# Expert layer of a diffusion trunk: half of the u-products moved into a joined selection-and-gates stage and kept in DRAM

## The chip, the cores and the metric

The kernel runs on one core of one Trainium2 chip. The time is that of the device in microseconds (us). Three runs of the kernel before are shown: 3641.54, 3643.89 and 3648.51 us, median 3643.89. Engines: PE (TensorE matmuls; PEld its weight loads), DVE (VectorE), ACT (ScalarE), POOL (GpSimd), SP (the queue that issues the DMAs).

## The reference, cut to what matters

Two layers, each a token mixer and then a PEER expert mixer over N = 384 tokens of width 1024. The change is in the PEER part, which runs once per layer:

```python
def _peer(h, w_q, sub_keys, u_tab, v_tab):          # PEER_HEADS 8, PK_TOPK 16, N_KEYS 128, PK_DIM 256
    x = h.reshape(N, D)
    q = (x @ w_q).reshape(N, PEER_HEADS, 2, PK_DIM // 2)
    s = jnp.einsum("nhcd,ckd->nhck", q, sub_keys)
    s1, i1 = lax.top_k(s[:, :, 0], PK_TOPK)
    s2, i2 = lax.top_k(s[:, :, 1], PK_TOPK)
    cand_s = (s1[..., :, None] + s2[..., None, :]).reshape(N, PEER_HEADS, PK_TOPK * PK_TOPK)
    cand_i = (i1[..., :, None] * N_KEYS + i2[..., None, :]).reshape(N, PEER_HEADS, PK_TOPK * PK_TOPK)
    top_s, pos = lax.top_k(cand_s, PK_TOPK)
    idx = jnp.take_along_axis(cand_i, pos, axis=-1)
    gate = jax.nn.softmax(top_s, axis=-1)
    ...
        act = jax.nn.gelu(jnp.einsum("thkd,td->thk", u_tab[ib], xb)) * gb
        return jnp.einsum("thk,thkd->td", act, v_tab[ib])
```

There are 128 x 128 = 16384 experts; each token uses 8 x 16 of them.

## The kernel before

The kernel does not gather experts. It computes all 16384 for all tokens, in 128 blocks of 128 experts, and multiplies each activation by a gate that is zero for experts a token did not pick. Per layer `peer` runs four blocks of engine programs, each closed by a barrier:

- `transpose_modulate` turns X, modulates it into HT (fp32), and splits it into h_hi and h_lo (fp32r), so that three fp32r products stand for one fp32 product. Meanwhile SP loads the query weights.
- `peer_select`: for each of 3 token tiles, 4 groups: PE makes queries (fp32, 32 matmuls, L729) and scores (L709); DVE takes the top 16 of each row of 128 scores in two rounds of MAX8, FIND_INDEX8 and MATCH_REPLACE8 (`top16`), then the top 16 of 112 candidate pairs per head, then the digits of the positions and the key numbers (L825, L828, L829) and the softmax. `picks` transposes gates and key numbers to [keys of a token, token].
- `peer_gates`: for each token, DVE and ACT make two one-hot matrices in fp32 (first_one_hot L899, second_gated L902 and L969), PE multiplies them (L932), and ACT writes the 128 x 128 gates of the token out of PSUM (L981); SP stores groups of 32 tokens to the DRAM tensor spread_gates. In layer 0 this stage also makes the modulation rows of layer 1 (ada_w, 12 chunks of 512 columns, L939, L922).
- `peer_experts`: per block n, `hidden` (24 matmuls 128x384 into hidden_ps, L1088), GELU on ACT (L1130), gate multiply and split on DVE (act L1166, act_hi L1169, act_lo L1171), and `outs` (18 matmuls 128x512 that add to out_ps, L1104). ACT and DVE split each u and v block into high and low parts (u_hi L1118, u_lo L1151, v_hi L1124, v_lo L1156). PE's order is hidden(n+1), then the out products of block n. SP keeps double buffers of four blocks each for U and V (2 MB a load) and for the gates. The middle turns are hardware loops of 8 blocks.

Each engine runs its list of instructions strictly in the order written; semaphores (`wait_ge`, `then_inc`) order engines against each other.

Of the kernel before, what the change touches and what calls it, by code (L numbers as in the profile page):

```python
# [86 lines left out]
def build(nc, I, O):  # L87
# [25 lines left out]
    with top:  # L113
# [96 lines left out]
        def transpose_modulate(HT, l, first, split=None, ahead=()):  # L210
# [3 lines left out]
            with ExitStack() as st:  # L214
                PT = ps(st, "xt_ps", [P, 4, CH])
                PG = ps(st, "gate_ps", [P, 2, 2, CH])
                COLS = sb(st, "gate_cols", [P, KB, 2, P])
# [450 lines left out]

        def peer_select(HT, W, w_in, KEY, key_in, GI):


            with ExitStack() as st:
                NQ, NC = 2 * PH, 112
                QT = sb(st, "q_t", [P, 2, 4, P])
                S = sb(st, "scores", [P, 2, 4, N_KEYS])
                SR = sb(st, "scores_rest", [P, 4, N_KEYS])
                V = sb(st, "key_top", [P, TT, NQ, TOPK])
                IX = sb(st, "key_at", [P, TT, NQ, TOPK], U32)
                IB = sb(st, "key_at_b", [P, NQ, TOPK], BF16)
                CA = sb(st, "cand", [P, PH, NC])  # L680
                CB = sb(st, "cand_rest", [P, PH, NC])
                TV = sb(st, "top_v", [P, PH, TOPK])
                TP = sb(st, "top_at", [P, PH, TOPK], U32)
                DI = sb(st, "digits", [P, 4, PH * TOPK], U32)
                HI = sb(st, "is_rest", [P, PH * TOPK])
                DF = sb(st, "digit_diff", [P, 2, PH * TOPK])
                AB = sb(st, "digit_b", [P, 2, PH * TOPK], BF16)
                IO = sb(st, "iota_b", [P, TOPK], BF16)
                EQ = sb(st, "is_digit", [P, PH * TOPK, TOPK], BF16)
                GS = sb(st, "picked", [P, TT, 3, PH * TOPK])  # L690
                SUM = sb(st, "gate_sum", [P, PH])
                PJ = ps(st, "q_ps", [P, 2, CH])
                PS = ps(st, "score_ps", [P, 2, CH])
                PT = ps(st, "pick_ps", [P, 2, CH])
                (q_done, q_taken, s_done, s_taken, s_used, v_step, e_in, e_out, picked, turned, gi_done) = (
                    sem(st, n) for n in ("q_done", "q_taken", "s_done", "s_taken", "s_used", "v_step", "e_in", "e_out",
                                         "picked", "turned", "gi_done"))
                block = st.enter_context(nc.Block())

                NG = 4  # L700

                @block.tensor
                def _(pe):
                    def scores(g):
                        pe.wait_ge(q_taken, g + 1)
                        if g >= 2:
                            pe.wait_ge(s_taken, g - 1)
                        for i in range(4):
                            mm = pe.matmul(PS[:, g % 2, i * P:(i + 1) * P], QT[:, g % 2, i, :], KEY[:, i % 2, :], start=True, stop=True)  # L709
                        mm.then_inc(s_done, 1)  # L710

                    def picks(t):

                        pe.wait_ge(picked, t + 1)
                        if t >= 2:
                            pe.wait_ge(gi_done, t - 1)
                        for kind in range(3):
                            mm = pe.transpose(PT[:, t % 2, kind * P:(kind + 1) * P], GS[:, t, kind, :], ident)
                        mm.then_inc(turned, 1)

                    for g in range(TT * NG):
                        t, c = divmod(g, NG)
                        if t == 0:
                            pe.wait_ge(w_in[c], 16)
                        if g >= 2:
                            pe.wait_ge(q_taken, g - 1)
                        for i in range(4):
                            for k in range(KB):
                                mm = pe.matmul(PJ[:, g % 2, i * P:(i + 1) * P], W[:, c, k, i * P:(i + 1) * P],  # L729
                                               HT[:, k, t * P:(t + 1) * P], start=(k == 0), stop=(k == KB - 1))  # L730
                        mm.then_inc(q_done, 1)
                        if g == 0:
                            pe.wait_ge(key_in, 16)
                        else:
                            scores(g - 1)
                    scores(TT * NG - 1)
                    for t in range(TT):
                        picks(t)

                @block.scalar  # L740
                def _(act):
                    def scores(g):
                        act.wait_ge(s_done, g + 1)
                        if g >= 2:
                            act.wait_ge(s_used, g - 1)
                        act.activation(S[:, g % 2, :, :], PS[:, g % 2, :].rearrange("p (i k) -> p i k", i=4), ACT.Copy).then_inc(s_taken, 1)
                        if g % NG == NG - 1:
                            t = g // NG
                            act.wait_ge(e_in, t + 1)
                            act.activation(TV[:, :, :], TV[:, :, :], ACT.Exp).then_inc(e_out, 1)  # L750

                    for g in range(TT * NG):
                        act.wait_ge(q_done, g + 1)
                        if g >= 2:
                            act.wait_ge(s_done, g - 1)
                        act.activation(QT[:, g % 2, :, :], PJ[:, g % 2, :].rearrange("p (i l) -> p i l", i=4), ACT.Copy).then_inc(q_taken, 1)
                        if g:
                            scores(g - 1)
                    scores(TT * NG - 1)
                    for t in range(TT):  # L760
                        act.wait_ge(turned, t + 1)
                        act.activation(GI[:, :, t * P:(t + 1) * P], PT[:, t % 2, 0:3 * P].rearrange("p (k t) -> p k t", k=3),
                                       ACT.Copy).then_inc(gi_done, 1)
                    act.wait_ge(gi_done, TT)

                @block.vector
                def _(dve):
                    v = Steps(dve, v_step)
                    v.seq(dve.tensor_copy(IO[:, :], iota[:, 0:TOPK]))
# [19 lines left out]
                    for t in range(TT):  # L789
                        for c in range(NG):  # L790
                            g = t * NG + c
                            dve.wait_ge(s_taken, g + 1)
                            top16([(S[:, g % 2, i, :], SR[:, i, :], V[:, t, 4 * c + i, :], IX[:, t, 4 * c + i, :]) for i in range(4)])
                            dve.sem_inc(s_used, 1)
# [29 lines left out]
                        for c in range(2):  # L824
# [9 lines left out]
                                          ALU.mult).then_inc(picked, 1)  # L834
                        dve.wait_ge(picked, t + 1)

        def peer_gates(GI, WD, ada, ahead):

# [1104 lines left out]
```

## Time and profile before

| | |
|---|---|
| median of the three runs | 3643.89 us |
| profiled execution: span, first to last instruction | 3646.5 us |
| PE busy / DVE busy / ACT busy, of the span | 3253.8 (89%) / 1872.8 (51%) / 1183.3 (32%) us |
| granted TensorE clock, mean | 0.942 |
| DMA moved | 485.05 MB, mean 133 GB/s |

The profiled execution's span lies inside the spread of the runs; no other time of that execution is given. "Busy" of PE counts modelled ends of pipelined matmuls: a stage that shows PE busy all of the time is issuing matmuls all of the time. The granted clock is a share of 2.4 GHz; 0.50 is the lower level, 1.2 GHz.

### The profile page before, as it was taken

To read this page: it belongs to the slowest core of one execution; us is meant where nothing else is said; L and a number is where in the kernel's file an instruction comes from. 1 tells how busy PE (TensorE), PEld (TensorE's weight loads), DVE (VectorE), ACT (ScalarE), POOL (GpSimd) and SP (SyncE) were. 2 spreads that over 40 slices of the span, in tenths; PEclk is the share of its full clock that TensorE was granted. 3 is DMA by queue.
4 is the path that set the end of the run, shared out by engine and by line. 5 is a ranking of instruction groups with operands and counts; after the bars stand their busy time and mean duration, and the time that the engine had idled before them with its cause. 6 is when DMAs were issued, how large, how long until landed. Compare 5 with 4: busy or idle time off the path is not lost. (4 is left out here: it accounts for less than half of the span.)

```text
span 3646.5 us, 46239 instructions
## 1 busy us (share of the span) xinstructions
PE 3253.8 (89%) x17304; PEld 2795.8 (77%) x17304; DVE 1872.8 (51%) x3994; ACT 1183.3 (32%) x1817; POOL 15.6 (0%) x24
## 2 busy tenths in 40 slices
PE   8995693998999999999996888556999999999997
PEld 2795392456999999999995857545999999999996
DVE  0324669664444444444445445998444444444445
ACT  0332010675322222223332331069323333333331
POOL 0000000000000000000000000000000000000000
PEclk9996896999999999999997899789999999999998
DMA  7321020765444444443431202034544444444450
GB/s 288 128 75 70 18 95 0 277 217 223 141 153 144 164 137 152 148 164 135 150 110 70 99 12 94 1 139 184 196 141 164 150 146 141 164 146 150 141 174 19
DMA packets 135421, 485.05 MB, mean 133 GB/s; under 512 B 5856, under 2 KB 105376, under 8 KB 108448
## 3 DMA queue, kind: packets, MB, share of 16 engines
q1 hardware_dynamic: 133920, 480.55, 36.9%
q10 hardware_dynamic: 1152, 3.20, 0.2%
q8 instruction: 58, 0.95, 0.1%
q0 software_dynamic: 256, 0.07, 0.0%
q14 instruction: 35, 0.29, 0.0%
HBM read 430.18 MB, written 53.61 MB: 133 GB/s over the span
## 5 line engine op out<-in xcount | busy, mean ns | idle before, releaser
L1088 PE MATMUL hidden_ps<-h_hi,u_hi 128*128 128x384 f32 x2048 | 688.7, 336 | 17.9 <-DVE u_lo L1151 17.9
L1088 PE MATMUL hidden_ps<-h_hi,u_lo 128*128 128x384 f32 x2048 | 688.9, 336 | 0.0
L1088 PE MATMUL hidden_ps<-h_lo,u_hi 128*128 128x384 f32 x2048 | 687.4, 336 | 0.0
L1104 PE MATMUL out_ps<-v_hi,act_lo 128*128 128x512 f32 x1536 | 602.7, 392 | 0.0
L1104 PE MATMUL out_ps<-v_lo,act_hi 128*128 128x512 f32 x1536 | 602.1, 392 | 0.0
L1104 PE MATMUL out_ps<-v_hi,act_hi 128*128 128x512 f32 x1536 | 597.2, 389 | 0.0
L1156 DVE TENSOR_TENSOR v_lo<-v_slot,v_hi 128x1024 fp32r<-128x1024 f32 x256 | 313.8, 1226 | 500.9 <-ACT v_hi L1124 500.9
L1124 ACT ACTIVATE v_hi<-v_slot 128x1024 fp32r<-128x1024 f32 x256 | 271.1, 1059 | 675.9 <-PE out_ps L1104 675.9
L1166 DVE TENSOR_TENSOR act<-gelu,w_ring 128x384 f32<-128x384 f32 x256 | 143.0, 558 | 620.1 <-ACT gelu L1130 620.1
L1088 PEld LDWEIGHTS hidden_ps<-h_hi,u_hi 128*128 128x128 f32 x2048 | 385.9, 188 | 27.9 <-ACT u_hi L1118 18.1
L1088 PEld LDWEIGHTS hidden_ps<-h_lo,u_hi 128*128 128x128 f32 x2048 | 385.7, 188 | 9.8
L1130 ACT ACTIVATE gelu<-hidden_ps 128x384 f32<-128x384 f32 x256 | 126.0, 492 | 802.4 <-PE hidden_ps L1088 802.4
L1088 PEld LDWEIGHTS hidden_ps<-h_hi,u_lo 128*128 128x128 f32 x2048 | 385.4, 188 | 0.0
L1104 PEld LDWEIGHTS out_ps<-v_hi,act_lo 128*128 128x128 f32 x1536 | 288.1, 188 | 60.7
L1104 PEld LDWEIGHTS out_ps<-v_lo,act_hi 128*128 128x128 f32 x1536 | 288.1, 188 | 55.4
L1104 PEld LDWEIGHTS out_ps<-v_hi,act_hi 128*128 128x128 f32 x1536 | 288.5, 188 | 54.4
L1151 DVE TENSOR_TENSOR u_lo<-u_slot,u_hi 128x1024 fp32r<-128x1024 f32 x256 | 311.7, 1218 | 19.0 <-ACT u_hi L1118 19.0
L932 PEld LDWEIGHTS spread_ps<-second_gated,first_one_hot 128*128 128x128 f32 x1536 | 192.6, 197 | 133.4 <-issue 74.7
L1118 ACT ACTIVATE u_hi<-u_slot 128x1024 fp32r<-128x1024 f32 x256 | 269.2, 1052 | 13.1 <-PEq L841 13.1
L932 PE MATMUL spread_ps<-second_gated,first_one_hot 128*128 128x128 f32 x1536 | 226.8, 293 | 39.8 <-DVE second_gated L902 32.1
L981 ACT ACTIVATE spread<-spread_ps 128x512 f32<-128x512 f32 x192 | 216.8, 1129 | 69.7 <-PE spread_ps L932 69.6
L729 PE MATMUL q_ps<-HT,peer_wq 128*128 128x128 f32 x1536 | 183.3, 282 | 5.9 <-PEq L214 5.9
(300 smaller groups left out, 3374.9 us busy)
## 6 DMA issues: line engine op xcount, KB each, us to landing
u_slot<-in_peer_u SPq DMA_DIRECT2D x64, 2048.0 KB, 8.2
v_slot<-in_peer_v SPq DMA_DIRECT2D x64, 2048.0 KB, 8.4
ada_w_ring<-in_ada_w SPq DMA_DIRECT2D x24, 2048.0 KB, 8.8
spread_gates<-spread SPq DMA_DIRECT2D x24, 2048.0 KB, 6.3
w_ring<-spread_gates SPq DMA_DIRECT2D x64, 768.0 KB, 7.0
even_w_ring<-in_even_w SPq DMA_DIRECT2D x16, 1024.0 KB, 4.9
peer_wq<-in_peer_w_q SPq DMA_DIRECT2D x8, 2048.0 KB, 17.5
odd_w_ring<-in_odd_w SPq DMA_DIRECT2D x6, 1536.0 KB, 6.5
```

The lines of the kernel that those rows point to most:

```text
L729: mm = pe.matmul(PJ[:, g % 2, i * P:(i + 1) * P], W[:, c, k, i * P:(i + 1) * P], HT[:, k, t * P:(t + 1) * P], start=(k == 0), stop=(k == K ...
L932: mm = pe.matmul(PW[:, q % 4, k * P:(k + 1) * P], LT[:, q % RB, k, :], RT[:, q % RB, k, :], start=True, stop=True)
L981: act.activation(WS[:, g, :, 4 * k:4 * k + 4].rearrange("p j t -> p t j"), PW[:, q % 4, :].rearrange("p (t j) -> p t j", t=4), ACT.Copy).t ...
L1088: mm = pe.matmul(PH_[:, b, 0:T], u[:, b, k * P:(k + 1) * P], x[:, k, :], start=(k == 0 and n == 0), stop=(k == KB - 1 and n == 2))
L1104: mm = pe.matmul(PO[:, t, c, :], a[:, b, t * P:(t + 1) * P], x[:, b, c * CH:(c + 1) * CH], start=(first and jj == 0 and n == 0), stop=(las ...
L1118: act.activation(UH[:, jj % 2, :], U[s][:, jj % JC, :], ACT.Copy).then_inc(uh, 1)
L1124: act.activation(VH[:, jj % 2, :], V[s][:, jj % JC, :], ACT.Copy).then_inc(vh, 1)
L1130: act.activation(G[:, jj % 2, :], PH_[:, jj % 2, 0:T], ACT.Gelu_apprx_tanh).then_inc(g_done, 1)
L1151: dve.tensor_tensor(UL[:, jj % 2, :], U[jj // JC % 2][:, jj % JC, :], UH[:, jj % 2, :].bitcast(F32), ALU.subtract).then_inc(ul, 1)
L1156: dve.tensor_tensor(VL[:, jj % 2, :], V[jj // JC % 2][:, jj % JC, :], VH[:, jj % 2, :].bitcast(F32), ALU.subtract).then_inc(vl, 1)
L1166: dve.tensor_tensor(A[:, b, :].rearrange("p (g t) -> p g t", t=TG), G[:, b, :].rearrange("p (g t) -> p g t", t=TG), W[:, jj // JC, :, (jj ...
```

## The change

The peer layer is laid out anew by hand in SBUF (class `Map`), and the two middle stages become one, `peer_front`:

- 64 of the 128 `hidden` products (EARLY = 64) run in `peer_front`. ACT puts their GELU into hidden_ring, SP writes it to the DRAM tensor hidden_early, four blocks at a time.
- Queries are made 128 columns at a time for all 384 tokens, as 24 fp32r matmuls 128x384 from h_hi and h_lo, with weights that ACT and DVE split into two parts; 16 such groups. Query weights arrive in eight loads of 1 MB.
- Selection goes by half-head (16 times, each time the score rows of the three token tiles), and the digits and the softmax are done once for all tokens.
- The one-hots are bf16, 16 tokens at once, from operands stored twice side by side; the gate is split in three bf16 parts, so each token takes three bf16 matmuls in place of one fp32. DVE makes all of them; ACT no longer does.
- Layer 0's modulation rows come from 48 pieces of 4 k-tiles x 256 columns, each k-tile going to its own strip of 32 output partitions.
- `peer_experts` then does blocks 64 to 127 whole and blocks 0 to 63 with `outs` only, their activations loaded from hidden_early. All loops are unrolled.

The diff, cut to its core:

```diff
+        EARLY = 64
+        SEL_N = 2 * PH
+        TAIL_N, GATE_N, LAST_N = (9, 3, 3, 4), T // 16, 5
+        assert SEL_N + sum(TAIL_N) + GATE_N + LAST_N == EARLY
+        def hidden_products(pe, PH_, UH, UL, HH, HL, n, uh, ul, g_done, h_done):
+            pe.wait_ge(uh, n + 1)
+            pe.wait_ge(ul, n + 1)
+            if n >= 2:
+                pe.wait_ge(g_done, n - 1)
...
+        def peer_front(l, M, shared, ada):
...
+                @block.sync
+                    for n in range(EARLY):
+                        if n % 2 == 0 and n // 2 + 2 < PH:
+                            wq_load(n // 2 + 2)
+                        if n % 4 == 3:
+                            u_load((n + 1) // 4 + 1)
+                        if n % 4 == 0 and n:
+                            spill(n // 4 - 1)
...
+                @block.tensor
+                    def mod_piece(m):
+                        half, kg = divmod(m, 2)
...
+                        for i in range(4):
+                            mm = pe.matmul(PR[32 * i:32 * i + 2, half % 2, 0:256], CT[:, 4 * kg + i, :], AW[:, m % SLOTS, i, :],
+                                           start=(kg == 0), stop=(kg == 1))
+                        mm.then_inc(aw_used, 1)
+                    def gates(h):
+                        pe.wait_ge(lr_ready, h + 1)
+                        for q in range(4 * h, 4 * h + 4):
+                            if q >= 4:
+                                pe.wait_ge(w_taken, q - 3)
+                            for k in range(4):
+                                tok = 4 * (q % 4) + k
+                                for part in range(3):
+                                    mm = pe.matmul(PW[:, q % 4, k * P:(k + 1) * P], L[:, h % 2, tok, :], R[:, h % 2, part, tok, :],
+                                                   start=(part == 0), stop=(part == 2))
+                            mm.then_inc(w_done, 1)
+                    for b in range(SEL_N):
+                        query(b)
+                        if ada is not None:
+                            mod_piece(3 * b)
+                        if b:
+                            scores(b - 1)
...
+                        hidden(b)
...
+                    n = SEL_N
+                    for t, few in enumerate(TAIL_N):
+                        for _ in range(few):
+                            hidden(n)
+                            n += 1
+                        if t < TT:
...
+                            picks(t)
+                    for h in range(GATE_N):
+                        gates(h)
+                        hidden(n)
+                        n += 1
+                    for _ in range(LAST_N):
+                        hidden(n)
+                        n += 1
...
+                @block.scalar
+                    def gelu(n):
+                        act.wait_ge(h_done, n + 1)
...
+                        act.activation(HG[:, m % 2, j, :], PH_[:, n % 2, 0:T], ACT.Gelu_apprx_tanh).then_inc(g_done, 1)
+                        high_part(n + 2)
...
+                @block.vector
+                    def low_part(n):
+                        dve.wait_ge(uh, n + 1)
+                        dve.tensor_tensor(UL[:, n % 2, :], U[n // JC % 2][:, n % JC, :], UH[:, n % 2, :].bitcast(F32),
+                                          ALU.subtract).then_inc(ul, 1)
+                    def one_hots(h):
+                        if h >= 2:
+                            dve.wait_ge(w_done, 4 * (h - 2) + 4)
+                        at = slice(16 * h, 16 * h + 16)
+                        shape = [P, 16, P // 2, 2]
...
+                        v.mark(dve.tensor_tensor(pairs(RM[:, :, :]), each(I2), keys, ALU.is_equal))
+                        dve.tensor_tensor(pairs(L[:, h % 2]), each(I1), keys, ALU.is_equal)
+                        v.wait()
+                        for part, g in enumerate((G1, G2, G3)):
+                            ins = dve.tensor_tensor(pairs(R[:, h % 2, part]), pairs(RM[:, :, :]), each(g), ALU.mult)
+                        ins.then_inc(lr_ready, 1)
+                        dve.wait_ge(lr_ready, h + 1)
+                    query_low(0)
+                    query_low(1)
+                    low_part(0)
...
+                    for b in range(SEL_N):
+                        low_part(b + 1)
+                        if b + 2 < SEL_N:
+                            query_low(b + 2)
+                        if b:
+                            select_keys(b - 1)
+                            if b % 2 == 0:
+                                select_pairs(b // 2 - 1)
+                    n = SEL_N + 1
+                    low_part(n)
+                    select_keys(SEL_N - 1)
+                    low_part(n + 1)
+                    select_pairs(PH - 1)
+                    low_part(n + 2)
+                    softmax_in()
+                    digits()
+                    low_part(n + 3)
...
+                    digit_pairs()
+                    low_part(n + 4)
...
+                    softmax_out()
+                    n += 5
+                    for t in range(TT):
+                        for c in range(2):
+                            key_numbers(t, c)
+                            low_part(n)
+                            n += 1
+                            key_sums(t, c)
+                            if c == 0:
+                                low_part(n)
+                                n += 1
+                    low_part(n)
+                    for t in range(TT):
+                        split_gate(t)
+                    low_part(n + 1)
+                    n += 2
+                    one_hots(0)
+                    for h in range(GATE_N):
+                        if n < EARLY + 2:
+                            low_part(n)
+                            n += 1
+                        if h + 1 < GATE_N:
+                            one_hots(h + 1)
+                    while n < EARLY + 2:
+                        low_part(n)
+                        n += 1
...
+        def peer_experts(l, M, shared, out=None):
...
+                ORDER = [*range(EARLY // JC, CHUNKS), *range(EARLY // JC)]
...
+                    hidden(EARLY)
+                    for o in range(N_KEYS):
+                        if o + 1 < N_KEYS and BLOCKS[o + 1] >= EARLY:
+                            hidden(BLOCKS[o + 1])
+                        outs(o)
...
+                    def v_part(o):
...
+                        if o >= 2:
+                            act.wait_ge(o_done, o - 1)
+                        act.activation(VH[:, o % 2, :], V[o // JC % 2][:, o % JC, :], ACT.Copy).then_inc(vh, 1)
...
+                    v_part(0)
+                    for o in range(N_KEYS):
+                        weigh(o)
+                        if BLOCKS[o] >= EARLY and BLOCKS[o] + 2 < N_KEYS:
+                            low_part(BLOCKS[o] + 2)
+                        if o + 1 < N_KEYS:
+                            v_part(o + 1)
```

## Rows read from the trace of the kernel before

**Rows 1.** Busy time by stage, both layers; (x) counts instructions, last columns: clock, DMA.

```profile
466.40:639.00 172.60, 105.54 (x873) 104.31 (x873) 138.62 (x652) 18.23 (x35) 0.00 (x0) 0.80 0.07 30
639.00:870.50 231.50, 217.66 (x1056) 117.12 (x1056) 139.16 (x384) 159.07 (x297) 0.00 (x0) 0.94 0.63 235
870.50:1939.50 1069.00, 1065.03 (x5376) 969.92 (x5376) 491.20 (x640) 322.20 (x386) 0.00 (x0) 1.00 0.42 146
2227.30:2398.00 170.70, 103.08 (x873) 101.85 (x873) 137.76 (x648) 17.41 (x32) 0.00 (x0) 0.80 0.07 28
2398.00:2547.00 149.00, 110.81 (x768) 95.36 (x768) 137.95 (x384) 144.77 (x288) 0.00 (x0) 0.98 0.45 187
2547.00:3619.50 1072.50, 1065.22 (x5376) 969.83 (x5376) 491.20 (x640) 322.19 (x386) 0.00 (x0) 1.00 0.43 147
```

**Rows 2.** The chain that ended last, in order of time: two neighbouring expert blocks.

```profile
2568.70 4.18 PE hidden_ps L1088 x24
2577.01 4.18 PE hidden_ps L1088 x24
```

**Rows 3.** Groups by line and shape: count, busy us, mean ns, idle before.

```profile
L1151 DVE TENSOR_TENSOR u_lo<-u_slot,u_hi 128x1024 fp32r<-128x1024 f32 x256 | 311.7, 1218 | 19.0 <-ACT u_hi L1118 19.0
L828 DVE TENSOR_TENSOR is_digit<-is_digit,key_at_b 128x2048 bf16<-128x2048 bf16 x12 | 14.7, 1224 | 0.4
L825 DVE TENSOR_TENSOR is_digit<-digit_b,iota_b 128x2048 bf16<-128x2048 bf16 x12 | 27.5, 2292 | 0.4
L829 DVE TENSOR_REDUCE picked<-is_digit 128x128 f32<-128x2048 bf16 x12 | 27.4, 2286 | 0.4
```

**Rows 4.** Selection on DVE in order of time, layer 1: start us, us, instruction.

```profile
2269.15 0.87 DVE L775 MAX8 key_top<-scores 128x8 f32<-128x128 f32 x4 [2.86 <-ACT scores L746]
2274.47 0.29 DVE L797 CAST key_at_b<-key_at 128x256 bf16<-128x256 uint32 x1
2275.87 1.51 DVE L775 MAX8 top_v<-cand 128x8 f32<-128x112 f32 x8
2285.08 0.17 DVE L808 COPY gate_sum<-top_v 128x8 f32<-128x8 f32 x1
2286.82 0.42 DVE L822 TENSOR_TENSOR digit_diff<-digit_diff,is_rest 128x256 f32<-128x256 f32 x1
```

**Rows 5.** One expert block in order of time, layer 0.

```profile
1001.87 0.56 DVE L1166 TENSOR_TENSOR act<-gelu,w_ring 128x384 f32<-128x384 f32 x1 [2.39 <-ACT gelu L1130]
1003.33 1.22 DVE L1151 TENSOR_TENSOR u_lo<-u_slot,u_hi 128x1024 fp32r<-128x1024 f32 x1
1005.27 0.33 PE L1088 MATMUL hidden_ps<-h_hi,u_hi 128*128 128x384 f32 x1
1005.47 1.06 ACT L1124 ACTIVATE v_hi<-v_slot 128x1024 fp32r<-128x1024 f32 x1 [2.68 <-PE out_ps L1104]
1006.56 1.23 DVE L1156 TENSOR_TENSOR v_lo<-v_slot,v_hi 128x1024 fp32r<-128x1024 f32 x1 [2.01 <-ACT v_hi L1124]
```

**Rows 6.** Windows of 5 us: queries at full clock, columns as in Rows 1.

```profile
2240.00:2245.00 5.00, 5.00 (x48) 5.00 (x47) 0.00 (x0) 1.19 (x2) 0.00 (x0) 1.00 0.01 3
```

**Rows 7.** Modulation and gate matmuls in order of time, layer 0.

```profile
699.47 1.02 PE L939 MATMUL mod_row_ps<-ada_w_ring,cond_t 128*2 128x512 f32 x2
700.42 1.16 PE L932 MATMUL spread_ps<-second_gated,first_one_hot 128*128 128x128 f32 x8
```

**Rows 8.** Windows of 1 us around a pause of PE, selection of layer 1.

```profile
2318.00:2319.00 1.00, 0.89 (x8) 0.70 (x7) 1.00 (x10) 0.00 (x0) 0.00 (x0) 1.00 0.00 0
2322.00:2323.00 1.00, 0.00 (x0) 0.00 (x0) 0.92 (x3) 0.00 (x0) 0.00 (x0) 0.79 0.00 0
2334.00:2335.00 1.00, 0.94 (x4) 0.94 (x5) 0.93 (x4) 0.98 (x3) 0.00 (x0) 0.50 0.00 0
2338.00:2339.00 1.00, 1.00 (x7) 1.00 (x6) 0.97 (x2) 0.00 (x0) 0.00 (x0) 0.50 0.00 0
2339.00:2340.00 1.00, 1.00 (x8) 1.00 (x8) 1.00 (x1) 0.00 (x0) 0.00 (x0) 0.67 0.00 0
```

More of the change, by code:

```diff
@@ L208, in load_ahead, with transpose_modulate @@
                 sp.dma_start(to, source).then_inc(landed, 16)
[L210 removed]
+        def transpose_modulate(HT, l, first, split=None, ahead=(), COLS=None):
             with ExitStack() as st:
@@ new lines, in build @@
+        TAIL_N, GATE_N, LAST_N = (9, 3, 3, 4), T // 16, 5
[5 more added lines that the diff above has]
+                pe.wait_ge(g_done, n - 1)
+            b = n % 2
+            for k in range(KB):
+                for part, (u, x) in enumerate(((UH, HH), (UH, HL), (UL, HH))):
+                    mm = pe.matmul(PH_[:, b, 0:T], u[:, b, k * P:(k + 1) * P], x[:, k, :],
+                                   start=(k == 0 and part == 0), stop=(k == KB - 1 and part == 2))
+            mm.then_inc(h_done, 1)
@@ L702, in _, with query @@
                 @block.tensor
                 def _(pe):
[L704 to L707, printed above, removed]
-                        for i in range(4):
-                            mm = pe.matmul(PS[:, g % 2, i * P:(i + 1) * P], QT[:, g % 2, i, :], KEY[:, i % 2, :], start=True, stop=True)
-                        mm.then_inc(s_done, 1)
+                    def query(b):
+                        pe.wait_ge(qh, b + 1)
+                        pe.wait_ge(ql, b + 1)
+                        if b >= 2:
+                            pe.wait_ge(q_taken, b - 1)
+                        for k in range(KB):
+                            for part, (w, x) in enumerate(((WQH, HH), (WQH, HL), (WQL, HH))):
+                                mm = pe.matmul(PQ[:, b % 2, 0:T], w[:, b % 2, k, :], x[:, k, :],
+                                               start=(k == 0 and part == 0), stop=(k == KB - 1 and part == 2))
+                        mm.then_inc(q_done, 1)
@@ new lines, in _ @@
+                    scores(SEL_N - 1)
+                    if ada is not None:
+                        for half in range(halves_by(SEL_N - 2), HALVES):
+                            mod_turn(half)
+                    n = SEL_N
[4 more added lines that the diff above has]
+                        if t < TT:
+                            if t == 0:
+                                pe.wait_ge(s_taken, SEL_N)
+                            if t == 0 and ada is not None:
+                                pe.wait_ge(mod_made, 1)
+                            picks(t)
@@ new lines, in spread_rows @@
+                    def spread_rows(q):
+                        act.wait_ge(w_done, q + 1)
+                        g, k = divmod(q, 8)
+                        if k == 0 and g >= 2:
+                            act.wait_ge(w_out[g % 2], 16 * (g // 2))
+                        act.activation(WS[:, g % 2, :, 4 * k:4 * k + 4], PW[:, q % 4, :].rearrange("p (t j) -> p j t", t=4),
+                                       ACT.Copy).then_inc(w_taken, 1)
+                    query_high(0)
+                    query_high(1)
@@ new lines, in _ @@
+                    score_rows(SEL_N - 1)
+                    n = SEL_N
+                    for t, few in enumerate(TAIL_N):
+                        for i in range(few):
+                            gelu(n)
+                            n += 1
+                            if t == 0 and i == 4:
+                                act.wait_ge(e_in, 1)
+                                act.activation(TV[:, :, :, :], TV[:, :, :, :], ACT.Exp).then_inc(e_out, 1)
+                        if t < TT:
+                            pick_rows(t)
```

782 lines of the change are left out of this document (384 added, 398 removed).

## The prediction, made before the changed kernel was run

> **What bounds the kernel now.** I read first the busy time by stage [rows 1]. In both expert stages PE issues matmuls all the time (1065 of 1069 and 1072.5 us) and the clock is at its upper level; two neighbouring blocks start 2577.01 - 2568.70 = 8.31 us apart, of which `hidden` takes 4.18 and the out products the other 4.13 [rows 2]. So 128 blocks cost 1063 us a layer, and only fewer or cheaper matmuls shorten this stage. The two stages before it are different: in selection DVE is busy for 138 of 172.6 us and PE for 105; in the gates stage of layer 1 DVE and ACT are busy for 138 and 145 of 149 us and PE for 111 [rows 1]. PE's gaps there are what the change can fill. From the end of `transpose_modulate` to the last out product the layers take 172.6 + 231.5 + 1069.0 = 1473 and 170.7 + 149.0 + 1072.5 = 1392 us.
>
> **Expert stage after.** 64 whole blocks x 8.31 = 532 us. The 64 out-only blocks need 4.13 us of PE each, but a new ring of waits lies beside them: v_hi can start only when PE has finished the block before (it starts 0.20 us after the next products, 1005.27 to 1005.47), v_lo ends 2.5 us after that point, and DVE then makes act, act_hi and act_lo, 1.46 us from 1001.87 to 1003.33 plus about 0.1 [rows 5]: 4.1 us, as long as PE's work. I take 4.15 (bounds 4.13 and 4.4), 266 us. With 2 us to start: 799 us, where 1069 and 1072.5 stood. That is what is gained, 270 to 274 us a layer. Per four out-only blocks DMA must move 2.0 MB of V and 1.5 MB of gates and activations in 16.6 us, 220 GB/s; queues have moved 235 over a stage at a share of 0.63 [rows 1], so I cost it at nothing; were it late, PE would wait on act.
>
> **Front stage, part A: 16 rounds of query, scores, `hidden`.** PE: query 24 matmuls 128x384 like those of `hidden`, 4.18; scores 3 fp32 matmuls, which show as 6 instructions at 5 us / 47 = 0.106, 0.7 with their wait [rows 6]; `hidden` 4.18: 9.1 us. DVE: two splits of 128x1024 at 1.22 [rows 3]; `select_keys`, three of the four sets that take 5.3 us from 2269.15 to 2274.47, some 4.1; `select_pairs` of three sets every second round, from eight sets in 9.2 us, 3.8 and 0.6 for the sums, 2.2 a round [rows 4]: 8.8 us. Two engines this close never fit perfectly: 9.3 us, 149 us (bounds 145 and 158). Start-up, the first splits and a cold clock: 5 us.
>
> Layer 0 adds three modulation pieces a round: 3 x 4 matmuls with 256 columns, 24 instructions. Two of 512 columns take 0.95 us (699.47 to 700.42 [rows 7]), so 0.24 each, 5.8 us a round if they run one after another. They go to four separate strips of the array, which the rows do not show; if neighbours overlap fully, a quarter, 1.5. [...] With 0.5 for turning the rows it adds 4.1 a round, 65 us (bounds 32 and 101). The gates stage of layer 0 no longer holds that work, which is in the 231.5 us.
>
> The Trainium skill (TensorE: Matmul & The Clock Gate, Part 3) states that small matmuls in different column strips run concurrently, three of them 2.38 times as fast. Counted so for all 24, the addition would be 2.4 + 0.5 a round, 19 us less than I take. No row here shows it.
>
> **Part B: rest of the selection, to the second set of one-hots.** The DVE list: nine low parts 11; keys and pairs 4.1 + 4.4; digits, softmax and copies 8; six rounds of key numbers, where the first compare now has pairs of adjacent bf16 in each operand and should go at the 1.22 us of the multiply, not at 2.29: 6 x (1.26 + 1.26 + 2.32) + 9 low parts = 40 [rows 3]; fifteen steps of gate splitting at 0.4, 6 (128x256 takes 0.42 [rows 4]); `one_hots(0)` and `(1)` 11.8. Sum 85 us. PE has 18 products there, 75 us, and waits for DVE. Bounds 78 and 100.
>
> **Part C, the gates, decides.** Follow the three lists. PE runs gates(h), then hidden(35+h), because 16 + 19 = 35 products come first. DVE has written low parts 0 to 32 before `one_hots(0)`; its loop then gives low 33, one_hots(1), low 34, one_hots(2), low 35, one_hots(3). So hidden(35+h) needs a low part that stands behind `one_hots(h+2)`, and `one_hots(h+2)` waits on w_done until gates(h) has left the buffer. Gates(h+1) has its operands but is queued behind hidden(35+h) on PE. Nothing overlaps: gates(h), one-hots, low part, hidden, gates(h+1). One turn:
> - signal to DVE 0.2;
> - five bf16 instructions of 2048 elements, 6.1 at 1.22 [rows 3], less 0.2 where no wait lies between: 5.9;
> - low part 1.2, signal 0.1;
> - hidden 4.2 [rows 2];
> - 48 bf16 matmuls of 128 columns, not in the trace. Below: fp32r matmuls of 384 columns come every 0.174 and of 512 every 0.229, which extrapolates to 0.066, 3.2 us in all; above: an fp32 instruction of 128 columns at 0.106, 5.1 us [rows 2, 5, 6]. Taken 4.1;
> - the clock. PE stands still for 7.4 us in each turn. In the trace PE stopped at 2318.9 and the clock fell inside 2322 to 2323; work began at 2334.06 and it rose only inside 2339 to 2340, with 6 to 7 instructions a microsecond before and 11 to 12 after [rows 8, 6]. If each burst begins with about 4.5 us at 1.2 GHz, half of that is lost: 2.2 (bounds 0 and 4).
>
> P = 0.2 + 5.9 + 1.3 + 4.2 + 4.1 + 2.2 = 17.9 us (14.8 to 20.7). The ring closes 22 times: 394 us. Around it: 8 for hidden(34) and gates(0), 17 for the last two pairs, whose low parts are free, 21 for five last products, 6 for the last store and the barrier.
>
> **The Trainium skill** (VectorE: DVE Perf Modes, What auto-detection actually checks) states that two 16-bit sources run at two elements a cycle if every tensor steps by one; that the inner run is only two long here is not ruled out by it. By that rule the 1.22 holds; L828 against L825 agrees.
> The TensorE page (the same skill, Back-to-back issue gap) states about 81 ns for a bf16 pair of load and matmul at 128 columns: 3.9 us for the 48.
>
> **Sum.** Front of layer 1: 5 + 149 + 85 + 8 + 394 + 17 + 21 + 6 = 685. Layer 1: 685 + 799 = 1484, against 1392: +92. Layer 0: 1484 + 65 = 1549, against 1473: +76. Together +168 on the span of 3646.5, about 3814; the span lies 2.6 above the median of the runs, so 3811 us, 4.6% slower. PE's own work falls by little; half of `hidden` leaves a stage that ran at PE's pace for one that runs in single file.
>
> **Rivals.**
> - *The ring does not close* (faster). If DVE got ahead so that gates, one-hots and products overlapped, the turn would be the longer of PE's 8.3 and DVE's 7.1, and 22 x 9.6 x 2 = 422 us would go: 3390. For it: two buffers exist, and the busy sums of each engine fit in such a turn. Against it: two buffers are exactly what the count uses up; one low part more ahead of `one_hots(0)` would open the ring, and I count 33 of them twice. It decides if hidden(35) is found not to wait for low 35. Chance 0.09.
> - *The bf16 pairs run at one element a cycle* (slower still). L825, with one operand repeated element by element, took 2.29 [rows 3]. Five more such instructions add 5.4 us to each of 22 turns and 11 for the first two, 6 for the compares: about 135 a layer, 4080. Against it: no operand now repeats an element without a neighbour. Chance 0.07.
> - *The ring, at its floor*: clock held and matmuls at 0.066, P 14.8: 22 x 3.1 x 2 = 136 less, 3675. In the main case's range.
> - *A DMA bound in layer 0's part A*: 1.5 MB of modulation weights, 0.5 of queries and 0.5 of U per 13.4 us, 187 GB/s, under the 235 of [rows 1]. Chance under 0.01; it would add some 20.
>
> **Numbers.** Main case, 0.84: 3811; its own range, with P, part A and B and the out-only blocks at their likely ends, 3670 to 3950. What a measurement of this kernel can tell from no change is 0.2%, 7 us. Range for 8 in 10: 3650 to 4010, which leaves out the first two rivals and the farthest ends of P together. Faster 0.10 (the first rival and a sliver of the main case), same 0.01, slower 0.89.
>
> **What would show it.** Right: in the gates part of the front, PE idle for 7 to 8 us per turn, released by u_lo, and DVE's first one-hot of each turn released by the last gate matmul; one-hots at 1.22; turns of 17 to 19 us and a clock well under 1; expert stages of about 800 us. Wrong: turns near 8 to 10 us with PE never idle for more than 2; one-hots at 2.29; part A above 11 us a round in layer 1, which would be a wait that I have not seen; out-only blocks above 4.5.

## The result, and the profile after

The changed kernel takes 3750.32 us (3750.08 to 3750.88) where the one before takes 3644.7 (median of four runs, the three shown above and one more): 1.0293 times as long, 95% interval 1.0278 to 1.0308. The forecast was 3811 us, slower. The page of the changed kernel, its busy times and the granted clock in 40 slices:

```profile
span 3748.2 us, 42291 instructions
PE 3189.9 (85%) x17496; PEld 2790.0 (74%) x17496; DVE 1906.5 (51%) x3491; ACT 1014.9 (27%) x1503; POOL 15.7 (0%) x24
PEclk9996899977679999999997999996767999999998
```

PE is busy for 64 us less than before, and the kernel is 106 us longer. The two long dips to 7 and 6 in the clock, slices 9 to 12 and 28 to 31, are the gates parts of the two layers (the 6 in slice 4 was there before, and the 7 in slice 22 lies between the two peer layers). Busy times by window (columns as in [rows 1]): for layer 0 part A, and for each layer part B, the gates part and the expert stage.

```profile
466.40:664.50 198.10, 192.98 (x1336) 162.04 (x1336) 127.91 (x579) 61.57 (x104) 0.00 (x0) 0.98 0.68 227
664.50:757.00 92.50, 81.07 (x451) 78.64 (x449) 82.26 (x130) 32.59 (x52) 0.00 (x0) 0.96 0.35 134
757.00:1121.00 364.00, 213.42 (x1584) 206.83 (x1584) 146.85 (x127) 73.71 (x131) 0.00 (x0) 0.71 0.28 111
1185.00:1985.00 800.00, 791.60 (x3813) 691.26 (x3812) 417.13 (x584) 225.74 (x255) 0.00 (x0) 1.00 0.46 164
2410.00:2501.00 91.00, 79.45 (x443) 77.19 (x443) 82.32 (x130) 32.76 (x50) 0.00 (x0) 0.98 0.35 136
2501.00:2865.00 364.00, 213.55 (x1582) 207.00 (x1583) 146.82 (x126) 73.49 (x131) 0.00 (x0) 0.71 0.28 111
2928.00:3724.00 796.00, 793.11 (x3820) 692.89 (x3819) 412.04 (x576) 226.10 (x254) 0.00 (x0) 1.00 0.47 165
```

The expert stages are what was promised: 800 us each where 1069 and 1072.5 stood [rows 1], with PE full. The loss lies ahead of them, most of it in two stretches of 364 us, where PE is busy for 59% of the time, at a mean clock of 0.71, and DVE for 40%. Neither of the two engines is full, and the DMAs are not either (share 0.28), so the two may be waiting for each other. A turn is one `hidden` product, the 48 matmuls of one set of gates, one set of one-hots (five DVE instructions) and one low part (u_lo). The timeline of DVE and PE over one turn; DVE's four other one-hot instructions, and most of the 24 matmuls of the product, are left out:

```profile
882.21 1.23 DVE L1127 TENSOR_TENSOR second_one_hot<-second_at,iota_b 128x2048 bf16<-128x2048 bf16 x1 [10.04 <-PE spread_ps L880]
...
888.01 1.23 DVE L1023 TENSOR_TENSOR u_lo<-u_slot,u_hi 128x1024 fp32r<-128x1024 f32 x1
889.33 0.66 PE L695 MATMUL hidden_ps<-h_hi,u_hi 128*128 128x384 f32 x1 [7.16 <-issue]
...
895.23 0.42 PE L695 MATMUL hidden_ps<-h_hi,u_hi 128*128 128x384 f32 x1
...
896.36 2.85 PE L880 MATMUL spread_ps<-second_gated,first_one_hot 128*128 128x128 bf16 x48
899.25 1.23 DVE L1127 TENSOR_TENSOR second_one_hot<-second_at,iota_b 128x2048 bf16<-128x2048 bf16 x1 [10.02 <-PE spread_ps L880]
```

Read it as one file. DVE makes the one-hots (882.21) and the low part (888.01, until 889.24); 0.09 us later PE starts the product, which takes until 896.36, then the 48 gate matmuls until 899.21; 0.04 us later DVE starts again. DVE stood for 10.0 us and PE for 7.2. The turn is 899.25 - 882.21 = 17.04 us. From the third set of one-hots to the last, 2508.04 to 2865.34 in layer 1 and 764.25 to 1121.11 in layer 0, there are 21 turns of 17.0.

The groups by line, over both layers:

```profile
L1127 DVE TENSOR_TENSOR second_one_hot<-second_at,iota_b 128x2048 bf16<-128x2048 bf16 x48 | 58.8, 1225 | 433.6 <-PE spread_ps L880 433.6
L695 PE MATMUL hidden_ps<-h_hi,u_hi 128*128 128x384 f32 x2048 | 753.3, 368 | 354.4 <-issue 337.9 <-PEq L706 16.5
L880 PE MATMUL spread_ps<-second_gated,first_one_hot 128*128 128x128 bf16 x2304 | 137.0, 219 | 0.0
L1080 DVE TENSOR_TENSOR is_digit<-digit_b,iota 128x2048 bf16<-128x2048 bf16 x12 | 14.6, 1221 | 0.1
L849 PE MATMUL mod_row_ps<-ada_w_ring,cond_t 128*2 128x256 f32 x384 | 29.4, 378 | 3.1 <-DMA ada_w_ring<-in_ada_w 3.1
```

DVE idles for 433.6 us before the first one-hot of a turn, every time until a gate matmul ends; PE idles for 354.4 us before the first matmul of a product, and 44 pauses of 7.2 us, 315 us, are those of the turns. The profile calls 337.9 of the 354.4 "issue", that is, it shows nothing that PE waited for. The timeline does: in the turn above u_lo ends 0.09 us before PE starts. So "issue" in this view can hide a semaphore wait, and the time of the last writer of the operand has to be looked up.

### The profile page after: what moved, and what is told of

The parts are those of the page before. It is cut to its first block and busy times, and to the rows that moved or that the text cites. A ratio compares the mean times of both kernels' runs of the same rounds, so it can differ in the third digit from the quotient of the medians.

```text
span 3748.2 us, 42291 instructions
## 1 busy us (share of the span) xinstructions
PE 3189.9 (85%) x17496; PEld 2790.0 (74%) x17496; DVE 1906.5 (51%) x3491; ACT 1014.9 (27%) x1503; POOL 15.7 (0%) x24
## 5 line engine op out<-in xcount | busy, mean ns | idle before, releaser
L695 PE MATMUL hidden_ps<-h_hi,u_hi 128*128 128x384 f32 x2048 | 753.3, 368 | 354.4 <-issue 337.9
L695 PE MATMUL hidden_ps<-h_lo,u_hi 128*128 128x384 f32 x2048 | 738.5, 361 | 0.0
L695 PE MATMUL hidden_ps<-h_hi,u_lo 128*128 128x384 f32 x2048 | 738.2, 360 | 0.0
L1328 DVE TENSOR_TENSOR v_lo<-v_slot,v_hi 128x1024 fp32r<-128x1024 f32 x256 | 313.7, 1225 | 455.6 <-ACT v_hi L1300 455.6
L695 PEld LDWEIGHTS hidden_ps<-h_lo,u_hi 128*128 128x128 f32 x2048 | 428.4, 209 | 4.8
L953 ACT ACTIVATE hidden_ring<-hidden_ps 128x384 f32<-128x384 f32 x128 | 62.9, 492 | 899.6 <-PE hidden_ps L695 899.4
L1127 DVE TENSOR_TENSOR second_one_hot<-second_at,iota_b 128x2048 bf16<-128x2048 bf16 x48 | 58.8, 1225 | 433.6 <-PE spread_ps L880 433.6
L1345 DVE TENSOR_TENSOR act<-gelu,w_ring 128x384 f32<-128x384 f32 x128 | 71.5, 559 | 304.5 <-ACT gelu L1309 304.5
L1023 DVE TENSOR_TENSOR u_lo<-u_slot,u_hi 128x1024 fp32r<-128x1024 f32 x132 | 161.5, 1225 | 106.3 <-ACT u_hi L946 102.3
L1309 ACT ACTIVATE gelu<-hidden_ps 128x384 f32<-128x384 f32 x128 | 63.0, 492 | 399.8 <-PE hidden_ps L695 399.8
L1349 DVE TENSOR_TENSOR act_lo<-act,act_hi 128x384 fp32r<-128x384 f32 x256 | 143.0, 559 | 8.9
L946 ACT ACTIVATE u_hi<-u_slot 128x1024 fp32r<-128x1024 f32 x132 | 138.5, 1051 | 0.0
```

What stands on the lines that cost most here:

```text
L695: mm = pe.matmul(PH_[:, b, 0:T], u[:, b, k * P:(k + 1) * P], x[:, k, :], start=(k == 0 and part == 0), stop=(k == KB - 1 and part == 2))
L946: act.activation(UH[:, n % 2, :], U[n // JC % 2][:, n % JC, :], ACT.Copy).then_inc(uh, 1)
L953: act.activation(HG[:, m % 2, j, :], PH_[:, n % 2, 0:T], ACT.Gelu_apprx_tanh).then_inc(g_done, 1)
L1023: dve.tensor_tensor(UL[:, n % 2, :], U[n // JC % 2][:, n % JC, :], UH[:, n % 2, :].bitcast(F32), ALU.subtract).then_inc(ul, 1)
L1127: v.mark(dve.tensor_tensor(pairs(RM[:, :, :]), each(I2), keys, ALU.is_equal))
L1309: act.activation(G[:, n % 2, :], PH_[:, n % 2, 0:T], ACT.Gelu_apprx_tanh).then_inc(g_done, 1)
```

## The experiments

All are compared with the kernel before in the same session (3644.33 us for the first four, 3643.61 for the rest) and told against the changed kernel's 3750.32, which was not run again. First come the four that were run together.

**One low part more ahead of the gates.** The DVE list alone is changed: low 33 is written before `one_hots(0)`, and every low part of the loop moves up by one place, so that low 35+h stands before `one_hots(h+2)` instead of behind it.

```diff
-                    n += 2
+                    low_part(n + 2)
+                    n += 3
                     one_hots(0)
```

> The ring opened from the other side: PE's order as in the changed kernel, but DVE makes one more low part (33) before the first one-hots, so that it is always one further ahead. Theory, the ring: the same turn of 7.2 us and the same time as with one product fewer ahead of the first gates, about 3320 us (3300 to 3350). Rival, that order helped only because PE had less before the gates: 3750.

Measured: 3306.21 us (3305.71 to 3308.32), 0.9074 of before (0.9059 to 0.9089), and 444 us under the changed kernel. The timeline of PE and DVE in its gates part, and the busy times in that part of layer 0:

```profile
844.13 2.85 PE L880 MATMUL spread_ps<-second_gated,first_one_hot 128*128 128x128 bf16 x48
...
847.02 1.22 DVE L1127 TENSOR_TENSOR second_one_hot<-second_at,iota_b 128x2048 bf16<-128x2048 bf16 x1 [0.27 <-PE spread_ps L880]
...
851.10 2.85 PE L880 MATMUL spread_ps<-second_gated,first_one_hot 128*128 128x128 bf16 x48
```

```profile
757.00:921.00 164.00, 161.71 (x1658) 156.38 (x1657) 158.30 (x137) 77.87 (x138) 0.00 (x0) 1.00 0.65 260
```

The turn is 7.0 to 7.3 us, PE and DVE are both full (162 and 158 of 164 us), the clock is at its upper level throughout, and DVE waits 0.27 us where it waited 10. The same instructions, the same buffers, the same waits; only each low part of the loop stands one set of one-hots, five instructions, earlier. 22 turns x 9.9 us x 2 layers (17.04 us a turn against 7.13 on average) is 436 of the 444; two pauses of 2.5 us ahead of the first gates of each layer, where PE waited for low 33 and low 34, went too.

**One product later.** The same lead, given on PE's side: gates(0) comes before product 34, so that hidden(34+h) follows gates(h).

```diff
-        TAIL_N, GATE_N, LAST_N = (9, 3, 3, 4), T // 16, 5
+        TAIL_N, GATE_N, LAST_N = (9, 3, 3, 3), T // 16, 6
```

> One product fewer ahead of the first gates: TAIL_N (9, 3, 3, 3), LAST_N 6; nothing else changes. Theory, the ring: hidden(34+h) now follows gates(h), its low part stands before the one-hots that wait for gates(h), so PE's product and gates (4.2 + 2.9 = 7.0 us) run beside DVE's one-hots and low part (5.8 + 1.2 and signals, 7.2 us). A turn of 17.06 us becomes 7.2 us, 22 times in each layer: 433 us less, about 3320 us (3300 to 3350), clock back at 1.0 in the gates part. Rival, the front stage is slow because of what it moves (weights, stores, spills) or because of DVE's own work: then the turns stay above 12 us and the time above 3530. Rival, the buffers alone: no change, 3750.

Measured: 3313.06 us (3311.32 to 3313.97), 0.9093 (0.9077 to 0.9108). It is the distance between the two lists that counts, not which list moves. The 7 us over the version before come mostly from the start of the gates: here low 33 still stands behind the first set of one-hots, and PE waits for it once in each layer. In layer 0:

```profile
750.52 0.41 PE L695 MATMUL hidden_ps<-h_hi,u_hi 128*128 128x384 f32 x1 [2.53 <-issue]
```

**PE kept at work while it waits.** 36 extra matmuls of 384 columns, whose result nothing reads, between the gates and the product of a turn.

```diff
                         gates(h)
+                        if h < GATE_N - 2:
+                            for i in range(36):
+                                pe.matmul(PT[:, 0:T], HH[:, i % KB, 0:P], HH[:, i % KB, :], start=True, stop=True)
                         hidden(n)
```

> As the changed kernel, with 36 matmuls 128x384 into a free PSUM bank between gates(h) and the product behind it, whose output nobody reads; they fill 6.3 of the 7.2 us in which PE waits. Theory, the clock is a cost of its own in the ring: the product takes 4.2 in place of 7.0 us, the turn 14.2 in place of 17.06, 22 times in each layer: about 3625 us (3610 to 3645), though PE does 1584 more matmuls. Rival, the slow start of each product comes from the wait itself (weights, semaphores), not from the clock: 3750 or a little more.

Measured: 3633.13 us (3630.29 to 3637.91), 0.9973 (0.9963 to 0.9983): 117 us are won with work that is thrown away. The timeline of DVE, and the busy times in 21 turns of layer 0, where the clock is at its upper level throughout (0.71 in the changed kernel's gates part):

```profile
879.11 1.22 DVE L1130 TENSOR_TENSOR second_one_hot<-second_at,iota_b 128x2048 bf16<-128x2048 bf16 x1 [7.26 <-PE spread_ps L880]
893.37 1.23 DVE L1130 TENSOR_TENSOR second_one_hot<-second_at,iota_b 128x2048 bf16<-128x2048 bf16 x1 [7.24 <-PE spread_ps L880]
```

```profile
764.00:1064.00 300.00, 281.94 (x2277) 272.54 (x2275) 146.83 (x126) 71.40 (x128) 0.00 (x0) 1.00 0.33 133
```

The ring still closes (DVE waits for the gates in each turn), but the turn is 14.26 us in place of 17.04. So 2.8 us of each turn is the clock, and the other 14.2 are the work in single file.

**The modulation pieces in one strip.** The four matmuls of a piece that went to four column strips of the array all go to the first one. They still read and multiply the same operands; the sum is then made in PSUM.

```diff
-  mm = pe.matmul(PR[32 * i:32 * i + 2, half % 2, 0:256], CT[:, 4 * kg + i, :], AW[:, m % SLOTS, i, :],
-                 start=(kg == 0), stop=(kg == 1))
+  mm = pe.matmul(PR[0:2, half % 2, 0:256], CT[:, 4 * kg + i, :], AW[:, m % SLOTS, i, :],
+                 start=(kg == 0 and i == 0), stop=(kg == 1 and i == 3))
```

> The four matmuls of each modulation piece all go to the first two output partitions and add up there, in place of four strips of partitions; the sum is the same. Layer 0 alone. If the strips run side by side, which would explain that 8 instructions take 0.54 us, one strip gives 8 x 0.24 = 1.9 us a piece, 4.1 us a round, 66 us more: about 3815 us (3800 to 3825). If 256 columns with two-column weights are cheap anyway: 3750.

Measured: 3809.08 us (3807.9 to 3811.49), 1.0454 (1.0436 to 1.0471), 59 more than the changed kernel. One piece in the timeline of PE, first of the changed kernel, then with one strip:

```profile
561.11 0.61 PE L849 MATMUL mod_row_ps<-ada_w_ring,cond_t 128*2 128x256 f32 x8
561.65 0.94 PE L840 MATMUL score_ps<-keys_t,q_t 128*128 128x128 f32 x6
```

```profile
556.85 1.89 PE L849 MATMUL mod_row_ps<-ada_w_ring,cond_t 128*2 128x256 f32 x8
558.67 0.94 PE L840 MATMUL score_ps<-keys_t,q_t 128*128 128x128 f32 x6
```

From the start of a piece to the next instruction: 0.54 us in four strips, 1.82 in one, 3.4 times as much. 48 pieces x 1.28 us = 61, where the kernel lost 59. The page of the Trainium skill that the prediction named (TensorE: Matmul & The Clock Gate, Part 3) was right that strips run concurrently, for a pair of fp32 passes too.

Three questions were left: whether a third buffer would do what the order did, what running products among the gates is worth at all, and what PE waits for in the 8 us before the expert stage.

**A third one-hot buffer, the lists as in the changed kernel.** To make room, V's first chunk is loaded after the last gates instead of before the first.

```diff
-                L = M.at("first_one_hot", M.phase, [P, 2, 16, P], BF16)
+                L = [M.at(f"first_one_hot{i}", o, [P, 16, P], BF16) for i, o in enumerate((M.phase, M.phase + 4096, M.v0 + 12288))]
...
-                        if h >= 2:
-                            dve.wait_ge(w_done, 4 * (h - 2) + 4)
+                        if h >= 3:
+                            dve.wait_ge(w_done, 4 * (h - 3) + 4)
```

> The DVE order is left as it is in the changed kernel, and the one-hots get a third buffer, so that those of turn h+2 wait for the gates of turn h-1, not of turn h. If it is the pair of order and buffer that closes the ring, then from the end of one gates to the end of the gates two turns on are 5.7 + 1.2 (DVE) + 4.2 + 2.85 (TensorE) and some 0.2 of hand-over = 14.1 us, 7.1 a turn instead of 17.06, and the time is about 3310 us (3300 to 3345). Rival, by which low_part's place in the list alone matters, whatever the buffers: 3750.

Measured: 3327.38 us (3326.26 to 3330.68), 0.9131 (0.9117 to 0.9145). Two turns of it:

```profile
853.43 1.23 DVE L1125 TENSOR_TENSOR second_one_hot<-second_at,iota_b 128x2048 bf16<-128x2048 bf16 x1 [0.27 <-PE spread_ps L878]
860.39 1.23 DVE L1125 TENSOR_TENSOR second_one_hot<-second_at,iota_b 128x2048 bf16<-128x2048 bf16 x1
867.69 1.23 DVE L1125 TENSOR_TENSOR second_one_hot<-second_at,iota_b 128x2048 bf16<-128x2048 bf16 x1 [0.27 <-PE spread_ps L878]
```

14.26 us for two turns. The rival, that low_part's place alone matters, falls: the ring needs order and buffer count together, and either opens it. The kernel is 21 us slower than the one with the low part ahead. The first product of each expert stage (in layers 0 and 1), here and with the low part ahead:

```profile
969.64 0.66 PE L695 MATMUL hidden_ps<-h_hi,u_hi 128*128 128x384 f32 x1 [12.98 <-PEq L706]
2502.97 0.66 PE L695 MATMUL hidden_ps<-h_hi,u_hi 128*128 128x384 f32 x1 [13.74 <-PEq L706]
```

```profile
958.79 0.66 PE L695 MATMUL hidden_ps<-h_hi,u_hi 128*128 128x384 f32 x1 [8.48 <-PEq L706]
2480.16 0.66 PE L695 MATMUL hidden_ps<-h_hi,u_hi 128*128 128x384 f32 x1 [7.54 <-PEq L706]
```

It starts 10.9 us later in layer 0, and 22.8 us later by layer 1. In layer 0, 6.4 of them are there when the front's last product ends (956.67 against 950.31), 5.1 of these from two pauses of 2.5 us before the first gates, since low 33 and 34 still stand behind the first two sets of one-hots. The other 4.5 are the longer pause before the expert stage, where V's chunk is issued 5.7 us ahead of the last store. That the chunk holds the store up was not tried by itself. The buffer cost memory and a late load; moving the low part cost nothing.

**Gates without products.** The 24 products run behind the gates instead of among them. (Four low parts stay among the first turns; SP stores the gates in one go.)

```diff
-        TAIL_N, GATE_N, LAST_N = (9, 3, 3, 4), T // 16, 5
+        TAIL_N, GATE_N, LAST_N = (9, 3, 3, 4), T // 16, 29
...
                         gates(h)
-                        hidden(n)
-                        n += 1
```

> No early product is left among the 24 gate turns; the 24 that stood there run behind the gates, at some 4.2 us each. A turn should then be five DVE operations (5 x 1.14 = 5.7 us, with TensorE's 2.85 us, or up to twice that at the low clock, under them): about 5.8 us, and 24 x (5.8 + 4.2) = 240 us a layer where the changed kernel takes 24 x 17.06 = 409 and the version with one low part ahead 24 x 7.1 = 170. If the single file of gates, product and one-hots is the whole loss, the time is about 3750 - 2 x 165 = 3420 us (3395 to 3450), that is 110 us above the version with one low part ahead: the worth of running the two together. Rival, by which the gates themselves are slow (one-hots or spreads near 10 us a turn without any product): 3600 or more.

Measured: 3451.8 us (3448.86 to 3455.16), 0.9473 (0.9459 to 0.9488), just beyond the expected range. The timeline of PE and DVE:

```profile
832.41 1.22 DVE L1122 TENSOR_TENSOR second_one_hot<-second_at,iota_b 128x2048 bf16<-128x2048 bf16 x1
832.43 2.85 PE L879 MATMUL spread_ps<-second_gated,first_one_hot 128*128 128x128 bf16 x48 [2.94 <-DVE second_gated L1126]
838.21 1.22 DVE L1122 TENSOR_TENSOR second_one_hot<-second_at,iota_b 128x2048 bf16<-128x2048 bf16 x1
838.23 5.30 PE L879 MATMUL spread_ps<-second_gated,first_one_hot 128*128 128x128 bf16 x48 [2.95 <-DVE second_gated L1126]
844.01 1.23 DVE L1122 TENSOR_TENSOR second_one_hot<-second_at,iota_b 128x2048 bf16<-128x2048 bf16 x1
```

The turn is 5.80 us, as expected, at DVE's pace. The excess of 32 us is in how I counted, not in the turn: I took 24 turns of 17.06 off the changed kernel, where only 22 are in the ring and the other two take 6.9 us each. With 22 at 17.06 and two at 6.9 the time comes to 3451. Counted from the other side it fits too: 24 x (5.80 + 4.18 - 7.13) = 68 us a layer over the version with the low part ahead, against 72.4 in layer 0 (last product ends at 1022.67 in place of 950.31) and 145.6 in all. So products among the gates are worth some 70 us a layer where the lists fit, and cost 150 where they don't.

**The last store waited for later.** On top of the low part ahead, SP waits for the stores of `hidden_early` just before the first load back, in the expert stage, instead of at the end of the front.

```diff
                     spill(EARLY // 4 - 1)
-                    for s in range(2):
-                        sp.wait_ge(hg_out[s], 16 * (EARLY // 8))
...
                     load_w(1)
+                    for s in range(2):
+                        sp.wait_ge(hg_out[s], 16 * (EARLY // 8))
                     load_hidden(0)
```

> One low part ahead, and the wait for the last store of the early products to DRAM moved from the end of the front to just before the first load back. The profile after has some 8 us between the last early product and the first work of the expert stage in each layer; if the store (4.3 us) ends it, 4 to 5 us a layer come back: about 3297 us (3293 to 3301) against 3306. Rival, by which the barrier between the stages or the last gelu ends it: 3304 to 3307, no difference.

Beside it the version with the low part ahead was run once more:

> The version with one low part ahead once more, for the comparison with the one whose spill is waited for later, on the same chip: 3306 us (3304 to 3309).

Measured: 3296.96 us (3294.25 to 3302.53), 0.9047 (0.9034 to 0.9059), and 3307.66 (3305.78 to 3307.8), 0.9077, for the version without it. The first matmul of layer 0's expert stage in the one and in the other:

```profile
954.91 0.66 PE L695 MATMUL hidden_ps<-h_hi,u_hi 128*128 128x384 f32 x1 [3.23 <-PEq L706]
```

```profile
955.36 0.66 PE L695 MATMUL hidden_ps<-h_hi,u_hi 128*128 128x384 f32 x1 [7.63 <-PEq L706]
```

PE's pause falls from 7.63 to 3.23 us in layer 0, and from 9.20 to 3.20 in layer 1: 10.4 us, beside 10.7 between the medians. The match is in part luck: the first expert blocks give back some 0.6 and 1.1 us of it. The two profiled executions are only 3.9 us apart, because the one of the later wait also lost 3.7 us in the first rounds of layer 0's part A, where its modulation weights came late and the clock was low. That the last store set most of the pause is shown; that it accounts for each of the 10.7 us is not. This is the fastest version measured, 9.5% under the kernel before and 12% under the changed one.

## Why the prediction was right, step by step

The mechanism was right, and so was its place: the ring low part, product, gates, one-hots of the gates part. Shown by the timeline (each step starts 0.04 to 0.09 us after the one before it ends), and by three edits that open it from three sides, each of which leaves the engines the same work: 3306, 3313 and 3327. The prediction said that one low part more ahead would open the ring; it did. It gave 3390 for an open ring; it is 3306. An open turn is 7.1 us and not 8.3, which makes 22 x 1.17 x 2 = 51 us; the terms outside the turn that were too high make 23, and the edit also takes away two pauses of 2.5 us ahead of the first gates in each layer, 10 us.

The time came out 61 us lower than forecast, and inside the main case's own range. Counted on the spans it is 66 (3748.2 against 3814): 24 in layer 1 (1460 against 1484), 38 in layer 0 (1511 against 1549), and 4 outside the peer layers. The clock inside the turn shown above, at the end of the product:

```profile
895.00:896.00 1.00, 1.00 (x6) 1.00 (x5) 0.00 (x0) 0.00 (x0) 0.00 (x0) 0.80 0.08 16
```

By terms:

- *The turn*: 17.9 forecast, 17.0 measured. The 48 bf16 matmuls take 2.85 us, not 4.1: the extrapolation from wider matmuls, given as the lower bound (3.2), was the nearer one. The group above gives 137.0 / 2304 = 0.0595 us for a matmul. The Trainium skill (TensorE: Matmul & The Clock Gate, Back-to-back issue gap) has about 81 ns for such a pair; the measurement, 59.5, decides. Against that the clock costs 2.85 us and not 2.2: product and gates take 899.21 - 889.33 = 9.88 us where at the upper level they take 7.03. The clock is at its lower level until inside 895 to 896, that is for some 6 of these us, after a pause of 7.2. I had taken 4.5 us, and misread [rows 8] by that: work began there at 2334.06, and the mean of 0.67 in 2339 to 2340 puts the rise at about 2339.7, so 5.6 us, half of which, 2.8, is what the turn shows. The two errors, 1.25 us too much for the gates and 0.65 too little for the clock, partly cancelled. From the end of part B to the last product: 414.6 us measured, 8 + 394 + 17 + 21 = 440 forecast; 19 of the difference is the turn, the rest the products behind the ring. This is the 24 us of layer 1, and the same again in layer 0.
- *Modulation in layer 0*: 65 forecast, about 51 measured. The pieces take 1.6 us a round, since the strips do run side by side. The 4.1 us a round of the sum holds 3.6 for them, a value between the bounds of 1.5 and 5.8 that no run shows; the lower bound was nearly right. The round as a whole takes 12.15 and 11.67 us by turns in layer 0 (563.53 to 575.68 is one of the long ones) and 9.02 in layer 1, so 2.9 more on average, 46 us in 16 rounds: the pieces 1.6, turning the rows 0.5 or 0.9 (0.5 taken), the rest in short gaps where one kind of matmul follows another. The other 5 us are a slower start. Had the pieces run one after another, 59 us would have been added, as the third experiment shows.
- *The expert stage*: 799 forecast, 799 measured in layer 1 (2922 to 3721). An out-only block takes 4.16 us; the ring of v_hi, v_lo and act beside it costs no more than that, as costed.
- *Part A and B*: 146 against 149, and 90 against 85, within their bounds. The first compare of `key_numbers` takes 1221 ns, the one-hots 1225, and not the 2292 ns of L825 in [rows 3]: with pairs of adjacent bf16 the repeated operand costs nothing extra, so the second rival (4080 us) falls. Here the trace agrees with the Trainium skill (VectorE: DVE Perf Modes, What auto-detection actually checks) also for an inner run of two.
- *The hand-over to the experts*: 8.2 us, 6 forecast. Moving the wait for the last store took 4.4 and 6.0 us of such pauses away, so that wait is more than half of it.
- *DMA*: no bound. Layer 0's part A needs its weights at 227 GB/s, and PE waited for them for 3.1 us in all.

So where did the gain go? The expert stages give back 542 us in both layers together (269 + 273). The stages ahead of them grow by 648, as the kernel is 106 us longer. 444 of these went when the ring was opened. The other 204 are the net of all else that changed in the front: 64 products more in each layer, and cheaper queries, selection and gates. No run separates them. With these alone the kernel is 338 us faster than before.

## What to carry to other kernels

When two engines work through lists in a fixed order and hand buffers to each other in both directions, write down for one turn which item each waits for, by number; if following the waits from a gates stage leads back to the next gates stage through every piece of work, the turn is the sum of the pieces and not the longest. Busy shares alone don't tell it. What opened the ring here was distance: one item more of lead on either list, or one more buffer. The lead cost nothing, so look for it first. Where PE stands still in each turn, the clock's loss can come on top, here 2.8 of 17 us.

## What was not expected of the hardware

- 128-column bf16 matmuls, each with its own weights, follow each other every 59.5 ns, less than the 66 ns extrapolated from fp32r matmuls of 384 and 512 columns.
- Four strips give 3.4 times the rate of one (0.54 against 1.82 us for eight instructions), though each matmul uses two columns of its strip.
- With a pause of 2.9 us and 2.85 us of matmuls in every turn (the gates without products) the clock does not settle: neighbouring turns show the same 48 matmuls at 2.85 and at 5.30 us, which is the one level and nearly the other. It cost nothing there, as DVE's 5.8 us covered both.
- 36 matmuls that compute nothing, put into each 7.2 us wait, made the kernel 117 us faster: the granted clock in the turns is 1.00 with them and 0.71 without.
